# Opening of a two-block network: high parts of x taken straight on ScalarE, squares moved behind them, the first granule in halves, the first unit in rounds of passes

### What is the reference?

```
def rmsnorm(x, g):
    y = x * rsqrt(mean(x * x, axis=-1) + EPS)
    return y * g
p = split_columns(rmsnorm(x, norm_g) @ w_in)      # w_in: 1024 x N_IN
```

### What was edited?

Five things are altered, all in the first stage:

- SP loads granule 0 as two halves, one behind x tile 0 and one behind x tile 1, where it was one transfer behind x tile 1. Each half has a semaphore of its own.
- ACT makes the high part of tile k straight from `xT`, with g as the per-partition scale of the copy. DVE makes the low part with one `scalar_tensor_tensor` (x times g minus high). DVE's eight multiplications by g and the buffer `xn` are gone from the opening.
- ACT's order is: high 0, first half of granule 0, high 1, second half, high 2 to 4, granule 1, high 5 to 7. The eight squares come behind all of that, in the side `scalar`: four ahead of granule 2's rounding and four ahead of the emptying of the first unit's banks.
- DVE makes all eight low parts first and the seven adds of squares behind them.
- PE runs the first unit in rounds: in each half of a granule (two tiles) it does high x high for both tiles and both jobs, then high x low of the weights, then low x high, and waits ahead of each round only for what that round reads. The two calls of `next(beside)` in a granule stay where they were.

```diff
             for k, (dst, src) in enumerate(arrive):
-                if k == 3:
-                    sp.dma_start(m.raw[:, raw_of(0), :], total[0]).then_inc(sem["raw0_loaded"], 16)
                 sp.dma_start(dst, src).then_inc(sem[f"arrived{k}"], 16)
+                if k == 1:
+                    sp.dma_start(m.raw[:, raw_of(0), 0:GRAN // 2], total[0][:, 0:GRAN // 2]).then_inc(sem["half_loaded"], 16)
+                if k == 2:
+                    sp.dma_start(m.raw[:, raw_of(0), GRAN // 2:GRAN], total[0][:, GRAN // 2:GRAN]).then_inc(sem["raw0_loaded"], 16)
...
+            def passes(unit, n, g, ops):
+                high, low = unit["passes"]
+                last = n == unit["granules"] - 1
+                for two in (0, 2):
+                    if two:
+                        next(beside, DONE)
+                    for q in range(3):
+                        for k in (two, two + 1):
+                            for i, job in enumerate(unit["jobs"]):
+                                tile, pairs = ops[i][k]
+                                if i == 0 and q == 0:
+                                    if g == 0 and two == 0:
+                                        pe.wait_ge(sem["half_high"], 1)
+                                    else:
+                                        pe.wait_ge(sem["high_ready"], g + 1)
+                                    pe.wait_ge(sem[high], tile + 1)
+                                if i == 0 and q == 1:
+                                    pe.wait_ge(sem["low_ready"], 2 * g + two // 2 + 1)
+                                if i == 0 and q == 2:
+                                    pe.wait_ge(sem[low], tile + 1)
...
                 lead = arrivals.scalar(act, sem)
                 next(lead)
-                high(0)
+                act.wait_ge(sem["half_loaded"], 16)
+                act.activation(m.wh[:, 0, 0:GRAN // 2], m.raw[:, 0, 0:GRAN // 2], ACT.Copy).then_inc(sem["half_high"], 1)
+                next(lead)
+                act.wait_ge(sem["raw0_loaded"], 16)
+                act.activation(m.wh[:, 0, GRAN // 2:GRAN], m.raw[:, 0, GRAN // 2:GRAN], ACT.Copy).then_inc(sem["high_ready"], 1)
                 next(lead)
                 high(1)
                 next(lead)
...
         def to_high(k):
-            act.wait_ge(sem[done], k + 1)
-            act.activation(m.x.high(k), xn[:, k, :], ACT.Copy).then_inc(sem[high], 1)
+            act.wait_ge(sem[f"arrived{k + 1}"], 16)
+            act.activation(m.x.high(k), m.xT[:, k, :], ACT.Copy, scale=gain[:, k:k + 1]).then_inc(sem[high], 1)
...
         for k in range(KD):
             dve.wait_ge(sem[high], k + 1)
+            dve.scalar_tensor_tensor(out=m.x.low(k), in0=m.xT[:, k, :], scalar=gain[:, k:k + 1], in1=m.x.high(k).bitcast(F32),
+                                     op0=ALU.mult, op1=ALU.subtract).then_inc(sem[low], 1)
+        for k in range(1, KD):
+            dve.wait_ge(sem[sq], k + 1)
+            if k > 1:
+                dve.wait_ge(sem[added], k - 1)
+            dve.tensor_tensor(squares[:, 0, :], squares[:, 0, :], squares[:, k, :], ALU.add).then_inc(sem[added], 1)
         yield
...
     def scalar(act, sem):
-        yield from turns(2)
+        for k in range(KD):
+            act.activation(squares[:, k, :], m.xT[:, k, :], ACT.Square).then_inc(sem[sq], 1)
+            if k % 4 == 3:
+                yield
         act.wait_ge(sem[total], 1)
```

More of the change, by code:

```diff
@@ L200, in product_stage @@
     with stage(nc, *side.names, *(arrivals.names if arrivals else ()), "loaded", "xn_ready", "mm_ready", "tile_free", "granule_used", "act_evac", "dve_evac", "dve_own", "high_ready", "low_ready", "x_high", "late", "stored",
-               "x_low", "constants_set", *[f"raw{i}_loaded" for i in range(NRAW)], *[f"arrived{k}" for k in range(len(arrive))]) as (block, sem):
+               "x_low", "constants_set", "half_loaded", "half_high", *[f"raw{i}_loaded" for i in range(NRAW)], *[f"arrived{k}" for k in range(len(arrive))]) as (block, sem):
         def wait_used(eng, g):
@@ L241, in _ @@
             beside = side.tensor(pe, sem)
+            def passes(unit, n, g, ops):
[18 more added lines that the diff above has]
+                                    pe.wait_ge(sem[low], tile + 1)
+                                lhsT, rhs = pairs[q]
+                                ins = pe.matmul(job["out"](m.ps[:, bank[unit["first"] + i], :]), lhsT, rhs,
+                                                start=(n + k + q == 0), stop=(last and k == 3 and q == 2))
+                                if last and k == 3 and q == 2:
+                                    ins.then_inc(sem["mm_ready"], 1)
+                if not last:
+                    ins.then_inc(sem["granule_used"], 1)
             for u, unit in enumerate(units):
@@ L244, in _ @@
                     next(beside, DONE)
-                    if g >= split:
+                    if g >= split and not unit.get("passes"):
                         pe.wait_ge(sem["low_ready"], 2 * (g - split) + 1)
@@ L250, in _ @@
                     ops = [job["ops"](n, m.wh[:, split_of(g), :], m.wl[:, split_of(g), :]) for job in unit["jobs"]]
+                    if unit.get("passes"):
+                        passes(unit, n, g, ops)
+                        g += 1
+                        continue
                     order = [(i, k) for i in range(len(ops)) for k in range(len(ops[i]))]
@@ L346, in _ @@
                     wait_used(pool, g - NSPLIT)
-                pool.wait_ge(sem["high_ready"], g + 1 - split)
+                if arrivals and g == 0:
+                    pool.wait_ge(sem["half_high"], 1)
+                else:
+                    pool.wait_ge(sem["high_ready"], g + 1 - split)
                 for part in (slice(0, GRAN // 2), slice(GRAN // 2, GRAN)):
+                    if arrivals and g == 0 and part.start:
+                        pool.wait_ge(sem["high_ready"], 1)
                     pool.tensor_tensor(m.wl[:, split_of(g), part], m.raw[:, raw_of(g), part], m.wh[:, split_of(g), part].bitcast(F32),
@@ L577, in split_side, with arrival_sides, to_high @@
     return Side([high, low], lambda pe, sem: iter(()), scalar, vector)
-def arrival_sides(m, name, bank, gain, xn, squares):
-    done, high, low, sq, added, total, log, rstd = (f"{name}_{n}" for n in ("xn", "high", "low", "sq", "added", "sum", "log", "rstd"))
-    pairs = KD // 2
+def arrival_sides(m, name, bank, gain, squares):
+    high, low, sq, added, total, log, rstd = (f"{name}_{n}" for n in ("high", "low", "sq", "added", "sum", "log", "rstd"))
     def lead_scalar(act, sem):
-        def squared(k):
+        def to_high(k):
             act.wait_ge(sem[f"arrived{k + 1}"], 16)
-            act.activation(squares[:, k, :], m.xT[:, k, :], ACT.Square).then_inc(sem[sq], 1)
-        def to_high(k):
-            act.wait_ge(sem[done], k + 1)
-            act.activation(m.x.high(k), xn[:, k, :], ACT.Copy).then_inc(sem[high], 1)
-        squared(0)
-        squared(1)
+            act.activation(m.x.high(k), m.xT[:, k, :], ACT.Copy, scale=gain[:, k:k + 1]).then_inc(sem[high], 1)
+        act.wait_ge(sem["arrived0"], 16)
         to_high(0)
+        yield
         to_high(1)
         yield
-        for k in (2, 3):
-            squared(k)
+        for k in (2, 3, 4):
             to_high(k)
         yield
-        for k in range(4, KD):
-            squared(k)
+        for k in range(5, KD):
             to_high(k)
@@ L608, in lead_vector @@
     def lead_vector(dve, sem):
[L609 to L615, removed]
         for k in range(KD):
-            if k + 1 < KD:
-                by_gain(k + 1)
             dve.wait_ge(sem[high], k + 1)
[L620 to L625, removed]
+            dve.scalar_tensor_tensor(out=m.x.low(k), in0=m.xT[:, k, :], scalar=gain[:, k:k + 1], in1=m.x.high(k).bitcast(F32),
[5 more added lines that the diff above has]
+            dve.tensor_tensor(squares[:, 0, :], squares[:, 0, :], squares[:, k, :], ALU.add).then_inc(sem[added], 1)
         yield
@@ L641, in arrival_sides @@
     nothing = lambda eng, sem: iter(())
-    return Side([], nothing, lead_scalar, lead_vector), Side([done, high, low, sq, added, total, log, rstd], tensor, scalar, nothing)
+    return Side([], nothing, lead_scalar, lead_vector), Side([high, low, sq, added, total, log, rstd], tensor, scalar, nothing)
 def renormalise_side(m, name, gain, xn, at, inner, jobs):
@@ L2917, in build @@
         units, weights = first_products(0)
-        arrivals, first_sum = arrival_sides(m, "next", 7, m.c1("norm_g", 8), m.normed, arena[:, 0:8, :])
+        arrivals, first_sum = arrival_sides(m, "next", 7, m.c1("norm_g", 8), arena[:, 0:8, :])
+        units[0]["passes"] = ("next_high", "next_low")
         again = renormalise_side(m, "next", m.c1("norm_g", 8), m.normed, 0, 2, 4)
```

### What does the profiler show before the change?

How to read it: one execution, slowest core, us unless ns; L and a number is a source line. 1 busy time by engine, 2 the same in 40 slices (tenths; PEclk the granted TensorE clock), 3 DMA queues, 4 the chain that set the end, 5 groups by cost and what they waited for, 6 DMA issues and landing times. The chain is left out here.

```text
span 2284.9 us, 35526 instructions
## 1 busy us (share of the span) xinstructions
PE 2210.3 (97%) x14670; PEld 1709.9 (75%) x14670; DVE 1137.2 (50%) x1920; ACT 967.8 (42%) x1392; POOL 928.0 (41%) x711
## 2 busy tenths in 40 slices
PE   7999999999999999999999998989999999999997
PEld 5776677777877867777878777776766788888885
DVE  5554843334345538333342767764544657216425
ACT  5433355445244323554452356634366243222243
POOL 3342243334543413433344446623323455545543
PEclk9999999999999999999999999999999999999999
DMA  4221222112222202222223310002121233233322
GB/s 153 90 91 39 65 89 77 65 65 83 96 87 74 98 28 79 87 66 74 65 84 116 100 32 4 5 32 94 65 65 60 79 102 102 92 96 98 102 93 74
DMA packets 50556, 175.00 MB, mean 77 GB/s; under 512 B 6036, under 2 KB 7004, under 8 KB 50396
## 3 DMA queue, kind: packets, MB, share of 16 engines
q1 hardware_dynamic: 50396, 172.73, 23.4%
HBM read 170.60 MB, written 2.11 MB: 76 GB/s over the span
## 5 line engine op out<-in xcount | busy, mean ns | idle before, releaser
L349 POOL TENSOR_TENSOR w_low<-work,w_high 128x512 fp32r<-128x512 f32 x622 | 834.8, 1364 | 1244.1 <-ACT w_high L298 1244.1
L279 PE MATMUL ps<-x_high_tiles,w_high 128*128 128x512 f32 x1544 | 624.2, 404 | 17.9 <-POOL w_low L349 10.2
L298 ACT ACTIVATE w_high<-work 128x1024 fp32r<-128x1024 f32 x311 | 329.2, 1058 | 732.7 <-PE ps L279 729.0
L279 PE MATMUL ps<-x_low_tiles,w_high 128*128 128x512 f32 x1544 | 603.5, 391 | 0.8 <-DVE x_low_tiles L371 0.8
L279 PE MATMUL ps<-x_high_tiles,w_low 128*128 128x512 f32 x1544 | 602.8, 390 | 0.0
L279 PE MATMUL ps<-arena_parts,w_high 128*128 128x512 f32 x1264 | 398.7, 392 | 4.3 <-DVE arena L437 1.6
L279 PEld LDWEIGHTS ps<-x_high_tiles,w_high 128*128 128x128 f32 x1544 | 290.7, 188 | 119.4 <-issue 44.6
L279 PEld LDWEIGHTS ps<-x_low_tiles,w_high 128*128 128x128 f32 x1544 | 290.5, 188 | 64.0 <-DVE x_low_tiles L371 1.6
L279 PEld LDWEIGHTS ps<-x_high_tiles,w_low 128*128 128x128 f32 x1544 | 290.8, 188 | 63.1 <-issue 6.0
L279 PEld LDWEIGHTS ps<-arena_parts,w_high 128*128 128x128 f32 x1264 | 238.1, 188 | 57.2 <-issue 3.2
L279 PE MATMUL ps<-arena_parts,w_low 128*128 128x512 f32 x608 | 237.3, 390 | 0.0
(11 more groups left out here) (452 smaller groups left out, 2784.2 us busy)
## 6 DMA issues: line engine op xcount, KB each, us to landing
work<-w_first SPq DMA_DIRECT2D x178, 512.0 KB, 3.6
work<-w_second SPq DMA_DIRECT2D x134, 512.0 KB, 3.6
xT_sb<-xT SPq DMA_DIRECT2D x8, 256.0 KB, 6.1
outT<-arena SPq DMA_DIRECT2D x8, 256.0 KB, 2.1
arena<-distance_bias SPq DMA_DIRECT2D x4, 256.0 KB
small<-small SPq DMA_DIRECT2D x1, 815.5 KB, 4.9
arena<-consts SPq DMA_DIRECT2D x1, 544.0 KB, 3.7
base<-consts SPq DMA_DIRECT2D x1, 512.0 KB
```

What stands on the lines that cost most here:

```text
L279: ins = pe.matmul(out, lhsT, rhs, start=(n == 0 and k == 0 and q == 0), stop=(n == unit["granules"] - 1 and k == len(ops[i]) - 1 and q == 2))
L298: act.activation(m.wh[:, split_of(g), :], m.raw[:, raw_of(g), :], ACT.Copy).then_inc(sem["high_ready"], 1)
L349: pool.tensor_tensor(m.wl[:, split_of(g), part], m.raw[:, raw_of(g), part], m.wh[:, split_of(g), part].bitcast(F32), ALU.subtract).then_in ...
```

### What were the times without the change?

| | us |
|---|---|
| median of 3 executions | 2288.04 (2286.75 to 2289.01) |
| the profiled execution | 2286.69 |
| its span, first to last instruction | 2284.9 |
| PE busy | 2210.3 (97%) |
| DVE busy | 1137.2 (50%) |
| ACT busy | 967.8 (42%) |
| POOL busy | 928.0 (41%) |

### What did the forecast say?

PE, working for 97% of the span, bounds the kernel; a 3.1 us later sum plus 1.9 us of low clock make 5.0 us, so 2291.7 profiled and 2293.0 beside the median of 2288.04. Range 2287.4 to 2295.5.

### Faster or slower?

Run time stayed within half a per cent, up by 0.23%.

The changed kernel took 2292.85 us as the median of 11 executions (2290.89 to 2296.37), the kernel before 2287.14 in the same sessions (2285.21 to 2290.07). The ratio is 1.0023, with a 95% interval of 1.0015 to 1.0032 (3.4 to 7.3 us). The medians lie 5.7 us apart, where the prediction had 5.0. The profiled execution of the changed kernel has a span of 2291.1 us, 6.2 more than before.

The account below looks back on a forecast made before the run.

Parts of the forecast that it names:

- The place that decides: PE's end with granule 2 releases ACT's rounding of granule 4; nothing further down has slack for a later one.
- PE's start and the first unit: PE's first matmul at 6.0 against 9.41; first unit ends at 20.5 against 24.11, 3.6 us gained if nothing else intervened.
- POOL beside DVE: Ahead of granule 2: each POOL instruction lets one of DVE's through, so PE multiplies the summed squares 3.1 us later.
- The clock: Behind PE's 6.7 us idle ahead of granule 2: matmuls at 0.42 instead of 0.23 cost 1.9 us, bounds 0 and 3.8.
- the opening's 4.0 us: At the kernel's start, matmuls took 0.42 instead of 0.23 for 4.0 us; basis for the 1.9 us clock cost.
- The sum: Granule 2 on PE ends 3.1 + 1.9 = 5.0 us later, and all behind it shifts by as much.
- The stall without the clock: Same wait ahead of granule 2, clock cost near 0 to 1: 3.1 to 4.1 us, 2291.1 to 2292.1; chance 0.18.
- That adds aren't obstructed: PE's wait ahead of granule 2: sum ready between 23.45 and 25, -0.6 to +0.9, up to 1.9 more; chance 0.22.
- The worse case: Granule 1 lands later, by 1.5 us: 6.5 over, or 8.4 with twice the clock's cost, 2294.5 to 2296.4; chance 0.08.
- the unobstructed case: POOL leaves DVE's adds alone ahead of granule 2: -0.6 to +0.9, up to 1.9 more, midpoint 2288.9; chance 0.22.
- the first rival: Adds stall ahead of granule 2, clock stays or drops briefly: 3.1 to 4.1 us, 2291.1 to 2292.1; chance 0.18.

### Why was the prediction right, step by step?

- **The place that decides** was right: PE's wait for the seven adds ahead of granule 2. One run with that part undone and one with it alone (0.9999 and 1.0029) show it to be the place of the squares and their adds, and no other part.
- **PE's start and the first unit.** 6.58 against 6.0, and 21.2 against 20.5. ACT's function table was loaded at 3.99, behind the wait for x tile 0, instead of at the start, so high 0 began at 5.29 and not 4.72; and the first half of granule 0, taken for 5.3, was rounded at 5.91 here and, behind a wait for its transfer, at 6.23 to 6.55 in four other runs. Neither counted at the mark: PE waited at 15.03 for granule 1 all the same (0.47). Granule 1, for which I took nothing (bound 0.45), was 0.7 later, and this did count, since squares and adds hang on it.
- **POOL beside DVE.** I had the last low part at 18.45 (19.26 measured), and the adds from there to 27.15; they ended at 28.25. So the sum was multiplied 4.3 later than before instead of 3.1: 0.8 of the difference lies ahead of the adds and 0.3 in them (9.07 for the seven). That each POOL instruction holds one of DVE's fits: 9.07 is 3.7 more than seven adds at 0.76, the pace of a chain that POOL doesn't hold, which is 0.9 for each of four POOL instructions; a held add took up to 1.65, where I had 1.77, and the chain 0.76, where I had 0.72. The Trainium skill, "GPSIMD Engine Reference", section Key points, names two SBUF inputs as one condition of contention; the run with PSUM operands agrees, at 0.76 against 1.06 for an add.
- **The clock.** Forecast 1.9 us, measured 8.09 - 6.53 = 1.56, and 0.07 once PE was kept busy. The matmuls were 0.43 apart or more from 28.39 to about 31.1, where I had taken the opening's 4.0 us. Over the runs that idled over 2 us it was 1.6 to 3.0.
- **The sum.** 3.1 + 1.9 = 5.0 forecast, 4.3 + 1.56 = 5.84 at granule 4's rounding, 5.7 in the medians. Both terms were off, by +1.2 and -0.3, and it is luck that the second error hides part of the first. That nothing further down takes up a shift held: 5.84 at 30.64, 5.83 at 44.48 and 5.68 at 1348.10. That the medians lie as close to the mark as 5.7 is partly luck too, since the traces part by up to 3.5 us behind that point.
- **The rivals.** The stall without the clock would have given the 6.60 distance. That adds aren't obstructed fell to the 9.07. The worse case was half true: granule 1 was later, by 0.7 and not 1.5. (The midpoint of the unobstructed case is 2289.1 by its own bounds, -0.6 and +2.8, and not 2288.9; nothing else rests on it.) The row taken against the first rival, a low clock at 1772 behind a short idle, was weaker than I took it for: the changed kernel idles as long at that place and keeps its clock, as shown at the end.

### What carries over to other kernels?

An engine that starts 3 us sooner gains nothing while a short side computation, met in strict program order, ends later; ask of each piece of work that is put behind what it is the last input of. Fill the waits that the trace shows on the engine itself (2.69 us on ACT and 3.30 on DVE here) before putting anything behind other work. And count PE's idle time ahead of a long product twice, once as the wait and once as what the clock may cost behind it. Judge a shift of a few us by marks close to the change: further down each trace here had differences of its own of up to 3.5 us.

### What did the runs show of the hardware that was not expected?

- PE's clock fell to its lower level (1.2 GHz, 0.43 us for a matmul of 512 columns) behind an idle time of 2.36 us, and stayed high behind 1.15, 1.04 and 0.39. The length of the idle alone does not settle it. Late in the kernel PE idles 2.33 us at one place, in the kernel before (first line) and in the changed kernel (second):

```profile
1769.87 0.66 PE L2530 MATMUL ps<-base,tmp 128*128 128x128 f32 x4 [2.33 <-DVE tmp L2634]
1776.83 0.66 PE L2561 MATMUL ps<-base,tmp 128*128 128x128 f32 x4 [2.33 <-DVE tmp L2665]
```

In the kernel before the granted clock was 0.50 from 1772; in the changed kernel it stayed at 1.00:

```profile
1779.00:1781.00 2.00, 2.00 (x10) 1.65 (x9) 1.53 (x3) 0.70 (x1) 0.00 (x0) 1.00 0.00 0
```

- What the low stretch cost did not follow the length of the idle: 1.56 us behind 7.14, 2.6 behind 6.46, 3.0 behind 6.29, 2.4 behind 4.45, 1.6 behind 4.87 and 1.7 behind 2.36.
- An add of two SBUF tensors, 0.68 alone, took 1.3 on the average of seven beside POOL (9.07) and up to 1.65 singly; with one operand in PSUM it was not held up (0.76 in a chain, and 0.77 for two SBUF operands with POOL mostly idle), and neither was POOL (2.50 for its pair instead of 2.93 to 3.49).
- A first activation behind two waits had its table load at 3.99, behind the wait for x tile 0 that the profile names as its releaser. In the kernel before, with one wait ahead of the activation, the load was at 0.73 and nothing waited for it:

```profile
0.73 1.28 ACT L588 ACT_TABLE_LOAD   x1 [0.73 <-PEq L3198]
```
